# Shift and scale by narrow matmuls on PE, and LayerNorm's gain folded into the next modulation

## What was changed

The first eight modulation items come untransposed, and PE multiplies them with both condition columns (two-column single-precision matmuls). x is modulated and split in two halves; the context is handled behind the second item's low part. `dve_ln` prepares gain times scale and shift times scale plus shift (`FM`), PE transposes the normalized tokens before gain and shift, and `dve_ln_gain` applies gain and shift to the kept tokens in the next stage. The transposes go to the upper four banks of PSUM. In every stage with such a projection the low part of item 0 goes from POOL to DVE. The output is stored in two halves.

```diff
-STREAM = ([("ada0", n) for n in range(8)] + [("abin", 0), ("abin", 1)]
+STREAM = ([("adn", n) for n in range(8)] + [("abin", 0), ("abin", 1)]
...
     def pool_ln(i):
+        if i:
+            pool.wait_ge(*moved.now())
...
     def dve_ln(i, y_of, order=TILES, gated=None, mod=None):
+        if mod:
+            sc, sh = mod
+            dve.tensor_tensor(FM[:, 0:8], prm("lng")[:, 8 * i:8 * i + 8], sc, ALU.mult).then_inc(d.up(), 1)
+            dve.tensor_tensor(FM[:, 8:16], prm("lnb")[:, 8 * i:8 * i + 8], sc, ALU.mult).then_inc(d.up(), 1)
+            dve.wait_ge(*d.now())
+            dve.tensor_tensor(FM[:, 8:16], FM[:, 8:16], sh, ALU.add).then_inc(d.up(), 1)
...
-            if k == 2:
-                dve.wait_ge(*scale.at(2))
-                dve.wait_ge(ln.sem, 32 * (i + 1))
-                dve.tensor_tensor(xs[:, tb, :], xs[:, tb, :], lng, ALU.mult).then_inc(d.up(), 1)
...
         normalize(late, 2)
-        dve.wait_ge(*gain.at(1))
-        dve.tensor_tensor(xs[:, 0, :], xs[:, 0, :], lnb, ALU.add).then_inc(moved.up(), 1)
-        dve.wait_ge(*d.now())
-        dve.tensor_tensor(xs[:, 1, :], xs[:, 1, :], lnb, ALU.add).then_inc(moved.up(), 1)
+
+    def dve_ln_gain(i, after):
+
+        ln, moved = sg.of("ln_loaded", "ln_done")
+        dve.wait_ge(ln.sem, 32 * (i + 1))
+        for tb in range(2):
+            dve.wait_ge(*after(tb))
+            dve.tensor_tensor(xs[:, tb, :], xs[:, tb, :], lng, ALU.mult).then_inc(d.up(), 1)
+            dve.wait_ge(*d.now())
+            dve.tensor_tensor(xs[:, tb, :], xs[:, tb, :], lnb, ALU.add).then_inc(moved.up(), 1)
...
     def pe_turn():
         for tb in range(2):
-            pe.wait_ge(*moved.at(tb + 1))
+            pe.wait_ge(*scale.at(tb + 1))
...
-                t = pe.transpose(PS[:, c // 2, at:at + 128], xs[:, tb, c * 128:(c + 1) * 128], ident)
+                t = pe.transpose(PS[:, 4 + c // 2, at:at + 128], xs[:, tb, c * 128:(c + 1) * 128], ident)
...
     def pool_start():
+        pool.dma_start(PR[:, :], prm_d).then_inc(fetched["prm"], 16)
+        pool.dma_start(hT, xT_d.rearrange("(c p) t -> p c t", p=128)).then_inc(fetched["xT"], 16)
         pool.dma_start(CR[:, :], cnd_d[0].partition_broadcast(128)).then_inc(fetched["c"], 16)
-        pool.dma_start(CCR, cnd_d[1].partition_broadcast(128)).then_inc(fetched["cc"], 16)
...
+    def pe_start():
+
+        silu, = sg.here("silu")
+        pe.wait_ge(*silu.at(1))
+        for n in range(8):
+            wt = slot_of("adn", n).rearrange("p (c f) -> p c f", c=8)
+            pe.wait_ge(*loaded("adn", n))
+            for b in range(2):
+                at = 2 * (2 * n + b)
+                for c in range(8):
+                    t = mm(PS[:, 0, at:at + 2], wt[:, c, b * 128:(b + 1) * 128], condT[:, c, :], c == 0, c == 7)
+            t.then_inc(read_of("adn", n), 1)
...
     def dve_start():
-        for n in range(8):
-            dve_ada("ada0", n, CR[:, :], mod0, CCR, modc, TMP[:, 0:1024])
+        dve_lo(ab, "abin", 0, 0)
         dve.wait_ge(fetched["prm"], 16)
+        dve.wait_ge(*read_done("adn", 7))
...
+            if c % 4 == 3:
+                t.then_inc(x_in.up(), 1)
+        for q in range(2):
+            dve.wait_ge(*x_hi.at(q + 1))
+            c = slice(4 * q, 4 * q + 4)
+            dve.tensor_tensor(XL[:, c, :], hT[:, c, :], XH[:, c, :].bitcast(F), ALU.subtract).then_inc(x_lo.up(), 1)
...
             if n == 0:
                 dve_lo(ab, "abin", 1, 1)
+                dve_context()
...
         def dve_route():
-            dve_hT(2 * layer, sc, sh, HH, HL)
+            dve_hT(2 * layer, HH, HL)
+            dve_lo(sp_, wq, 0, 0)
             for h in range(HEADS):
                 if h == 0:
                     dve_lo(sp_, wq, 1, 1)
+                    dve_ln_gain(2 * layer, turned_of(2 * layer))
...
         def pool_route():
-            pool_lo(sp_, wq, 0, 0)
...
-    sp.wait_ge(*sg["ln_done"].at(2))
-    sp.dma_start(out_d.rearrange("(t p) d -> p t d", p=128), xs).then_inc(stored, 16)
-    sp.wait_ge(stored, 16)
+    for tb in range(2):
+        sp.wait_ge(*sg["ln_done"].at(tb + 1))
+        sp.dma_start(out_d[tb * 128:(tb + 1) * 128, :], xs[:, tb, :]).then_inc(stored, 16)
+    sp.wait_ge(stored, 32)
```

More of the change, by code:

```diff
@@ L79 @@
 PRM = [("ab0", 48), ("ab1", 48), ("a20", 24), ("a21", 24),
-       ("sgub", 4), ("psc", 8), ("conv", 96)]
+       ("sgub", 4), ("psc", 8), ("conv", 96), ("cond", 16), ("lng", 40), ("lnb", 40)]
 ROWS = [("lam", 256), ("dng", 128), ("alog", 8), ("dt", 8), ("nw", 128), ("kept_end", 0), ("sg", 512), ("sb", 512)]
@@ L196, in build @@
     CR = sb("CR", 1024)
+    FM = sb("FM", 16)
     PS = nc.alloc_psum_tensor("PS", [128, 8, 512], F)
@@ L315, in transpose4, with dve_ada @@
         return t
-    def dve_ada(kind, n, cond, cols, cond2=None, cols2=None, junk=None):
+    def dve_ada(kind, n, cond, cols):
         wt = slot_of(kind, n)
@@ L323, in dve_ada @@
             at = 2 * n + b
-            if cond2 is not None:
-                if at:
-                    dve.wait_ge(*d.now())
[L327 to L334, removed]
+            t = dve.tensor_tensor_reduce(wb, wb, cond, 1.0, 0.0, ALU.mult, ALU.add, cols[:, at:at + 1])
+        t.then_inc(read_of(kind, n), 1)
     def dve_ada_end(kind, n, cols, bias, scales):
@@ L365, in pool_ln @@
     def pool_ln(i):
-        ln, = sg.of("ln_loaded")
+        ln, moved = sg.of("ln_loaded", "ln_done")
+        if i:
+            pool.wait_ge(*moved.now())
         for j in range(2):
@@ L376, in ln_parts, with dve_ln @@
         return SM[:, 0:24], SM[:, 24:28], SM[:, 28:30], SM[:, 30:32]
-    def dve_ln(i, y_of, order=TILES, gated=None):
+    def dve_ln(i, y_of, order=TILES, gated=None, mod=None):
         st, mv, rs, nm = ln_parts()
-        gate, ln, var, sd, nrm, scale, gain, moved = sg.of(
-            "gate", "ln_loaded", "ln_var", "ln_sd", "ln_shift", "ln_scaled", "ln_gain", "ln_done")
+        gate, var, sd, nrm, moved = sg.of("gate", "ln_var", "ln_sd", "ln_shift", "ln_done")
+        if mod:
[4 more added lines that the diff above has]
+            dve.tensor_tensor(FM[:, 8:16], FM[:, 8:16], sh, ALU.add).then_inc(d.up(), 1)
+        if i:
+            dve.wait_ge(*moved.now())
         dve.wait_ge(*(gated or gate.at(1)))
@@ L420, in dve_ln, with turned_of @@
         normalize(late, 2)
-        dve.wait_ge(*gain.at(1))
-        dve.tensor_tensor(xs[:, 0, :], xs[:, 0, :], lnb, ALU.add).then_inc(moved.up(), 1)
-        dve.wait_ge(*d.now())
-        dve.tensor_tensor(xs[:, 1, :], xs[:, 1, :], lnb, ALU.add).then_inc(moved.up(), 1)
+    def dve_ln_gain(i, after):
+        ln, moved = sg.of("ln_loaded", "ln_done")
+        dve.wait_ge(ln.sem, 32 * (i + 1))
[4 more added lines that the diff above has]
+            dve.tensor_tensor(xs[:, tb, :], xs[:, tb, :], lnb, ALU.add).then_inc(moved.up(), 1)
+    def turned_of(i):
+        return lambda tb: (sg["x_turned"].sem, 2 * i + tb + 1)
     def act_ln():
@@ L443, in act_ln, with act_hT @@
         scaled(1)
[L445 to L449, removed]
     def pe_turn():
-        moved, turned = sg.of("ln_done", "x_turned")
+        scale, turned = sg.of("ln_scaled", "x_turned")
         for tb in range(2):
-            pe.wait_ge(*moved.at(tb + 1))
+            pe.wait_ge(*scale.at(tb + 1))
             for c in range(8):
                 at = c % 2 * 256 + tb * 128
-                t = pe.transpose(PS[:, c // 2, at:at + 128], xs[:, tb, c * 128:(c + 1) * 128], ident)
+                t = pe.transpose(PS[:, 4 + c // 2, at:at + 128], xs[:, tb, c * 128:(c + 1) * 128], ident)
             t.then_inc(turned.up(), 1)
-    def act_hT(i, sc, sh, HH):
+    def act_hT(i, HH):
+        sc, sh = FM[:, 0:8], FM[:, 8:16]
         turned, h_dve, h_hi = sg.of("x_turned", "h_dve", "h_hi")
@@ L468, in act_hT @@
                 for c in (2 * q, 2 * q + 1):
-                    act.activation(hT[:, c, :], PS[:, q, c % 2 * 256:c % 2 * 256 + 256], ACT.Identity,
+                    act.activation(hT[:, c, :], PS[:, 4 + q, c % 2 * 256:c % 2 * 256 + 256], ACT.Identity,
                                    bias=sh[:, c:c + 1], scale=sc[:, c:c + 1]).then_inc(a.up(), 1)
@@ L474, in act_hT, with dve_hT @@
             act.copy(HH[:, 2 * q:2 * q + 2, :], hT[:, 2 * q:2 * q + 2, :]).then_inc(h_hi.up(), 1)
-    def dve_hT(i, sc, sh, HH, HL):
+    def dve_hT(i, HH, HL):
+        sc, sh = FM[:, 0:8], FM[:, 8:16]
         turned, h_dve, h_hi, h_lo = sg.of("x_turned", "h_dve", "h_hi", "h_lo")
@@ L481, in dve_hT @@
                 c = 2 * q
-                dve.tensor_scalar(hT[:, c, :], PS[:, q, 0:256], sc[:, c:c + 1], sh[:, c:c + 1], ALU.mult, ALU.add)
+                dve.tensor_scalar(hT[:, c, :], PS[:, 4 + q, 0:256], sc[:, c:c + 1], sh[:, c:c + 1], ALU.mult, ALU.add)
                 c = 2 * q + 1
-                dve.tensor_scalar(hT[:, c, :], PS[:, q, 256:512], sc[:, c:c + 1], sh[:, c:c + 1],
+                dve.tensor_scalar(hT[:, c, :], PS[:, 4 + q, 256:512], sc[:, c:c + 1], sh[:, c:c + 1],
```

(125 more changed lines are left out.)

## The program it belongs to

```python
def modulate(h, shift, scale):
    return h * (1.0 + scale) + shift
...
    sh1, sc1, g1, sh2, sc2, g2 = jnp.split((silu_c @ ada_w[i] + ada_b[i])[:, None, :], 6, axis=-1)
    hx = modulate(xs, sh1, sc1)
    csh1, csc1, cg1, csh2, csc2, cg2 = jnp.split(silu_cc @ ada_w[i] + ada_b[i], 6, axis=-1)
    hc = modulate(cs, csh1, csc1)
    yx, yc = mixer_ab(hx, hc, ...)
    xs = layer_norm(alpha * xs + g1 * yx, ln_g[i, 0], ln_b[i, 0])
    hx = modulate(xs, sh2, sc2)
    fx = peer(hx.reshape(-1, d), ...)
    xs = layer_norm(alpha * xs + g2 * fx, ln_g[i, 1], ln_b[i, 1])
```

## Baseline

| what | value |
|---|---|
| median of 3 runs | 2896.41 us |
| profiled execution | 2897.6 us, span 2896.3 us |
| PE busy | 2452.6 us (85%) |
| DVE busy | 1945.8 us (67%) |
| ACT busy | 1287.7 us (44%) |
| POOL busy | 559.1 us (19%) |
| chain that ended last | PE 63%, DVE 20%, ACT 9%, issue 5% |
| low parts on POOL (L522, 128x2048) | x42, 196.1 us, mean 4668 ns |

### Profiler output for the unedited kernel

How to read it: one execution, slowest core, us unless ns; L and a number is a source line. 1 busy time by engine, 2 the same in 40 slices (tenths; PEclk the granted TensorE clock), 3 DMA queues, 4 the chain that set the end, 5 groups by cost and what they waited for, 6 DMA issues and landing times.

```text
span 2896.3 us, 47425 instructions
## 1 busy us (share of the span) xinstructions
PE 2452.6 (85%) x18966; PEld 2203.6 (76%) x18966; DVE 1945.8 (67%) x3440; ACT 1287.7 (44%) x2151; POOL 559.1 (19%) x326
## 2 busy tenths in 40 slices
PE   0996769779999999986688799999999869767786
PEld 0994358779999999865587699999999649666785
DVE  7857379876666666554598866666666563456974
ACT  1234133764554455443435755554444334335313
POOL 1440035011111111001062021111111010022310
PEclk9997879989999999998899899999999989778898
DMA  7551224336666666543333266666666435122200
GB/s 278 190 204 64 73 102 146 102 137 214 214 213 216 217 218 218 208 163 102 117 131 117 88 218 219 218 214 214 215 217 222 171 114 178 59 97 102 88 1 15
DMA packets 64475, 456.00 MB, mean 157 GB/s; under 512 B 7136, under 2 KB 7264, under 8 KB 10752
## 3 DMA queue, kind: packets, MB, share of 16 engines
q1 hardware_dynamic: 60464, 438.40, 43.0%
q0 software_dynamic: 3792, 14.57, 1.4%
HBM read 451.89 MB, written 1.05 MB: 156 GB/s over the span
## 4 chain that ended last, share of the span: by engine, by line
PE 63%; DVE 20%; ACT 9%; issue 5%; POOL 1%; DMA 1%; PEldq 0%; PEld 0%; POOLq 0%; DVEq 0%; ACTq 0%
PE PS L289 62%; ACT rows L1314 2%; ACT HI L1384 2%; DVE h_part L488 1%; DVE Y L2110 1%; DVE route L1212 1%; DVE route L1209 1%; DVE route L1219 1%; DVE route L1205 1%; DVE Cl L1411 1%; POOL LO L522 1%; DVE TMP L327 1%; DVE route L1215 1%; ACT HI L1071 1%; DVE SM L872 1%
## 5 line engine op out<-in xcount | busy, mean ns | idle before, releaser
L289 PE MATMUL PS<-h_part,HI 128*128 128x256 f32 x4800 | 901.3, 289 | 61.1 <-ACT route L1172 26.2
L289 PEld LDWEIGHTS PS<-h_part,HI 128*128 128x128 f32 x4800 | 780.6, 196 | 82.1 <-issue 41.5
L289 PE MATMUL PS<-h_part,LO 128*128 128x256 f32 x2400 | 688.0, 287 | 0.0
L289 PEld LDWEIGHTS PS<-h_part,LO 128*128 128x128 f32 x2400 | 470.6, 196 | 0.0
L1340 POOL TENSOR_TENSOR TMP<-TMP,gT 128x512 f16<-128x512 f16 x192 | 227.9, 1187 | 1091.3 <-DVE TMP L1332 1091.3
L289 PE MATMUL PS<-HI,Ch 128*128 128x512 f32 x1024 | 340.5, 414 | 24.1 <-DVE Cl L1411 24.1
L1384 ACT CAST HI<-ring 128x1024 fp32r<-128x1024 f32 x256 | 268.3, 1049 | 195.4 <-PE PS L289 195.4
L1520 DVE TENSOR_TENSOR LO<-ring,HI 128x1024 fp32r<-128x1024 f32 x200 | 244.8, 1224 | 110.5 <-ACT HI L1384 105.5
L1508 DVE TENSOR_TENSOR LO<-ring,HI 128x1024 fp32r<-128x1024 f32 x200 | 244.9, 1225 | 109.3 <-ACT HI L1071 109.3
L289 PE MATMUL PS<-LO,Ch 128*128 128x512 f32 x1024 | 317.4, 391 | 0.0
L289 PE MATMUL PS<-HI,Cl 128*128 128x512 f32 x1024 | 316.6, 390 | 0.0
(11 more groups left out here) (363 smaller groups left out, 3897.2 us busy)
## 6 DMA issues: line engine op xcount, KB each, us to landing
ring<-w_uv SPq DMA_DIRECT2D x200, 1024.0 KB, 5.0
ring<-w_ada SPq DMA_DIRECT2D x48, 1024.0 KB, 6.1
ring<-w_up SPq DMA_DIRECT2D x28, 1024.0 KB, 4.8
ring<-w_down SPq DMA_DIRECT2D x28, 1024.0 KB, 4.8
ring<-w_ad SPq DMA_DIRECT2D x24, 1024.0 KB, 5.0
ring<-w_abin SPq DMA_DIRECT2D x16, 1024.0 KB, 4.9
ring<-w_wq SPq DMA_DIRECT2D x16, 1024.0 KB, 4.8
ring<-w_min SPq DMA_DIRECT2D x16, 1024.0 KB, 4.9
```

The lines of the kernel that those rows point to most:

```text
L289: return pe.matmul(out, lhsT, rhs, start=start, stop=stop)
```

## A guess before measuring

The prediction took weight transfers, not PE, to bound the start. Savings of 21 us there, 30 at five stage changes and 1 at the end sum to 52: 2844, predicted 2845 us, 8 in 10 between 2829 and 2867.

## On the chip

The kernel now needs 0.69% less time.

The changed kernel takes 2877.35 us (median of 4 runs, 2875.47 to 2878.84) against 2897.5 us for the kernel before (median of 4): ratio 0.9931, 95% interval 0.9913 to 0.9948. It is faster by about 20 us, where 52 were forecast, and lies outside the forecast range. In what follows PE is TensorE, DVE is VectorE, ACT is ScalarE and POOL is GpSimd; a record is one entry of the profile.

The account below looks back on a forecast made before the run.

Parts of the forecast that it names:

- gain and shift: At each stage change after a LayerNorm: 369.59 to 372.62, 3.0 us, leaves the path.
- The start: Before the first projection: PE starts near 44 instead of 67 us, 23 us, of which 2 are given back.
- the changes of stage: Five stage changes after a LayerNorm: net 6.4, say 6 us each, five times, 30 us.
- the price of the narrow matmuls: At the start: thirty-two 16-column matmuls took 6.98 us, 0.22 each, so an item of 16 needs about 3.5 us.
- PE is not the limit: At the start: PE's 128 two-column matmuls don't bound it; the transfers do.
- The limit that was named: At the start: transfers of 8 MB weights and some 5 MB beside, at 384 GB/s, end near 36 to 38 us.
- The tail: Between modulation and first matmul: the context's share moves behind that matmul, leaving about 6 of the 12 us.
- The context's work: After the first matmul: it holds DVE while the third item's low part waits, giving back 2 us.
- the early transposes: At each stage change: the first token block makes half of the transposes early, 1.8 of 3.67 us.
- The slow subtractions: At each stage change: two took 5.27 us beside POOL's low part; about 3.9 us leaves the path.
- the first low part: At each stage change: it moves to DVE behind the subtractions and adds 2.3 us.
- Mostly hidden: In the next stage: four DVE passes of gain and shift run while PE does its first projection.

Follow-up runs that it names:

- the run with the head start: Five matmuls of 512 columns on constant data put on PE ahead of the changed kernel's unchanged narrow matmuls; 2873.14 us, ratio 0.9918.

## Afterwards

### Why the direction was right and the size wrong

- **Main cause.** The start was forecast 21 us shorter and became about 6 us longer; the kernel is faster only because the changes of stage gave about 30 us. 128 single-precision matmuls with a two-column moving operand replaced reductions on DVE, and they run from 8.44 to 63.2 us with weight loads of 333 ns, as at a granted clock of 0.50 elsewhere, although PE has no gap. With the same matmuls fed 128 columns, the loads fall to 191 ns, the stretch from 54.8 to 31.5 us, and the kernel takes 2857.54 instead of 2877.35 us. With five 512-column matmuls ahead, the same narrow matmuls first take 0.119 us a record at a granted clock of 0.95 and then 0.212 us at 0.50. With half of the narrow matmuls the kernel takes 2856.4 us. With the old start put back and all else new it takes 2871.56 us.
- **The step that failed** was the price of the narrow matmuls, "0.22 each": the prediction read 32 records in 6.98 us in the kernel before as 32 matmuls. They were 16 (two token blocks, eight input blocks), and each had left two records, as each of the 128 narrow ones did (256 records). An item of 16 matmuls thus needs 7 us and not 3.5, eight need 55 us and not 27, and "PE is not the limit" fell with it: PE was later than the weights, not earlier. The 0.22 us, read at a granted clock of 0.50 from 2571 to 2580 us, was right for a record here too (0.214 us); that it would hold for the whole stretch was carried over with it without a reason.
- **How much hung on it.** With half of the narrow matmuls PE has the 27 us of work that the forecast gave it, and the kernel takes 2856.4 us, inside the forecast range of 2829 to 2867 us. So this step is 21 of the 32 us by which the forecast missed. The other 11 us are the late first projection and the later stretches, both below.
- **The limit that was named exists.** The prediction put the end of the weights' transfers at 36 to 38 us. With half of the narrow matmuls PE waits for weights, begins its last item at 34.69 us and ends at 38.3 us. The first projection then starts at 48.45 us and not at 44: on DVE the first projection item's low part stands ahead of the modulation, and in that run's chain its weights come at 38.3 us and the modulation begins at 43.07 us. No run had the low part behind the modulation.
- **The tail agreed by luck.** 6 us from the last narrow matmul to the first projection were forecast, and 63.2 to 69.34 us is 6.1, but only because PE was so late that this low part was already done. Where PE ends at 38.3 or 40.0 us, with half of the matmuls or with 128 columns, 10.2 us pass.
- **The context's work**, moved behind the first matmul, was to give back 2 us. From the first projection to the start of the last projection group of the first mixer the kernel loses 2.6 us (67.01 to 215.85 us before, 69.34 to 220.81 after), and 1.4 us more up to the last add ahead of the first LayerNorm's end; which work causes this was not separated.
- **The changes of stage were right in sum, in part by luck**: 30 us forecast, 30.3 us measured over five, and 25.9 us kept by all but the new start when the old start was put back. Single changes gave 4.9 to 7.4 us, where 6 were forecast for each. By the chains of waits, gain and shift gave 3.0 us into the first PEER and the delta rule and 2.4 into MoBA, and the early transposes 1.5 to 1.7. The slow subtractions gave about 3 and not 3.9, since ACT's modulation and cast of the next quarter of the tokens' columns (1.6 us) now stand where they stood. In the delta rule the first low part, forecast at 2.3 us, isn't waited for at all. The granted clock behind a change of stage was low either way, as forecast: 0.50 from 389.4 to 391 us before and from 388 to 392 us after, and in the delta rule 0.50 from 2571 to 2580 us before and from 2550 to 2560 us after.
- **"Mostly hidden" failed in the delta rule.** The four passes of gain and shift and the low parts on DVE were to hide behind PE's first projection of the next stage. The later stretches together are 7.0 us longer: 1.0 in the first PEER, 0.9 in pooling, 2.6 in the second PEER, 3.4 in the delta rule, and MoBA gains 0.9. In the delta rule the trace shows the passes in the path, ahead of a low part that the chain waits for. DVE's and POOL's timelines after the change:

```profile
2565.10 1.22 DVE L426 TENSOR_TENSOR XS<-XS,LN 128x1024 f32<-128x1024 f32 x1
2566.36 1.23 DVE L428 TENSOR_TENSOR XS<-XS,LN 128x1024 f32<-128x1024 f32 x1
2567.50 1.22 DVE L426 TENSOR_TENSOR XS<-XS,LN 128x1024 f32<-128x1024 f32 x1
2568.75 5.47 DVE L428 TENSOR_TENSOR XS<-XS,LN 128x1024 f32<-128x1024 f32 x1
2574.15 2.28 DVE L520 TENSOR_TENSOR LO<-ring,HI 128x2048 fp32r<-128x2048 f32 x1
```

```profile
2567.86 5.28 POOL L526 TENSOR_TENSOR LO<-ring,HI 128x2048 fp32r<-128x2048 f32 x1 [25.28 <-ACT HI L514]
```

And before, DVE and POOL at the same place of the stage:

```profile
2588.05 5.21 DVE L2110 SCALAR_TENSOR_TENSOR Y<-cv,PR,Y 128x256 f32<-128x256 f32 x2
```

```profile
2588.22 4.76 POOL L522 TENSOR_TENSOR LO<-ring,HI 128x2048 fp32r<-128x2048 f32 x1 [22.50 <-ACT HI L510]
```

The last add takes 5.47 instead of 1.23 us beside POOL's subtraction, while the multiply that had begun before it keeps its 1.22 us. Such a slow instruction isn't new there: before, beside the same subtraction of POOL, 17.3 us behind the stage's first matmul in both kernels, a pair of other DVE instructions took 5.21 us where the next two took 1.00. What is new are the four passes themselves, 4 x 1.2 us. From the first matmul of the stage to PE's return behind this wait it is 25.8 us before (2570.97 to 2596.78) and 30.6 after (2550.60 to 2581.24), 4.8 us more, of which 3.4 are left at the stage's end. The 2.6 us of the second PEER do not come from the passes: they end at 1430.1 us, and 119 us behind its first matmul that stage had lost only 0.1 us (1432.26 to 1551.26 before, 1422.44 to 1541.54 after). What they come from stays open, as do the 1.0 and 0.9 us.

### What to carry to other kernels

Count records against matmuls before a price per record is used: here a single-precision matmul left two, and 21 of the 32 us of the forecast's error hung on it. The reduction moved to PE gained nothing here from having only two moving columns: at weight loads of 333 ns a record took 0.214 us with 2 columns and 0.219 us with 128. Feeding the same loads more columns, even copies of the same ones, was 23 us faster over 128 matmuls, with the loads going from 333 to 191 ns, which is read here as a rise of the clock. Work shifted off the critical path to another engine has to be followed to the next result that this engine owes: four passes of 1.2 us ahead of a low part came back as 4.8 us in the delta rule.

### What the runs showed of the hardware that was not expected

- Two-column matmuls left PE slow although it had no gap: 54.8 us of them back to back ran with loads of 333 ns. With five 512-column matmuls ahead, the same matmuls began at a granted clock of 1.00 (loads of 192 ns) and went to 0.50 (333 ns) near 13.5 us without any idle time. With 128 columns the loads fell from 333 ns between 12 and 14 us and stayed down (191 ns in the median).
- The granted clock in the profile read 1.00 where loads took 333 ns, from 8.40 to 63.30 us of the changed kernel, at the start of the program, with no change of the clock shown before it. In the run with the head start, where the loads had fallen from 0.34 to 0.19 us by 6.76 us, loads of 333 ns stand in a stretch with 0.50 (15 to 58 us). So at the start of these programs the loads' duration told more than the clock column.
